# Moving splits, taps and copies in a chain of triangular solves (conv and RWKV mixer, one core)

## The chip, the cores and the metric

The kernel runs on one core of a Trainium2 chip. The metric is the device time of one execution in microseconds (us), from runs of the kernel before and the kernel after.

## The reference

Two blocks of two layers each transform an activation of 256 tokens by 1024 channels in float32. Every layer has two gated feed-forward halves of width 2816 around a mixer. The change lies in the mixer of the very first layer alone, which is computed once:

```python
p = h @ w_in                                  # 3232 columns: 1536 for the convolution, 1696 for RWKV
gate_b, gate_c, h_in = split(p_conv)
y_conv = gate_b * short_conv(gate_c * h_in)   # 3 taps over the tokens
...                                           # r, decay, k, v, a, b per head (8 heads of 64)
for t in tokens:                              # the scan, state S of 64x64 per head
    S = S * w_t + (S @ a_t) b_t + v_t k_t
    y_t = S @ r_t
...                                           # group norm, bonus, gate
return concat([y_conv, y_rwkv]) @ w_out
```

## The kernel before

Matrix products keep float32 accuracy by splitting each operand in two parts. A unit of weights of 512 KB is loaded into a slot of `raw_a` (four slots); ScalarE copies it into `hi_a` (`hi_unit`, line 345), VectorE subtracts to get `lo_a` (`lo_unit`, line 351), and TensorE multiplies three times. `split(n)` and `out_split(n)` emit the hi copy and the lo subtraction of unit n; `pair_products(s)` multiplies with units 2s and 2s+1, `evacuate(s)` copies the result out. The mixer has 13 pairs, units 0 to 25; units 26 and 27 are the first two of the eight units of the output weights, and `out_split(2, 3)` is units 28 and 29.

The scan is done in two chunks of 128 tokens, each cut in two blocks of 64, which gives four groups g of four heads for the solver. For each a triangular matrix has to be inverted. `matrices` (lines 1546 to 1548) copies the matrices out of PSUM on VectorE, twelve masked copies. Then come five levels, `level_products(l)`: TensorE makes y for the four groups (line 1574, after `level_masks(l)`, products on GpSimd, line 1559), ScalarE copies y out (1582), TensorE makes the corrections dx (lines 1596 and 1599), VectorE adds them to X (1609, in level 5 line 1611). `last_level` combines the two blocks (1624, 1639, 1650, 1659, 1666).

Between the levels stand eight fillers `products(c, j)` on TensorE (lines 1678 and 1680). Each waits until VectorE is done with the `keep_products` emitted before it (two masked copies, line 1690), since all use the same two banks:

```python
if "mm" in m:
    pe.wait_ge(dve_done, m["mm"])
```

`beside(c, j, ...)` puts a filler, one step of other work and the filler's keep into a level after y and before dx. The other work is the convolution: `conv_taps(i)`, i from 0 to 3 (one product, line 1385, and two multiply-adds, 1387), `conv_out` (1699), `conv_high` on ScalarE (1706) and `conv_low` on VectorE (1713). After the last level `token_rows` (1745) transposes, and `chunk_outputs` starts with line 1827, which waits for `conv_low`, and mixes the scan's products with the output projection (line 1766).

The order on each engine is the order in which the blocks are emitted: every engine has one queue and waits on semaphores. SP loads unit n when the lo part of unit n-4 is done.

Of the kernel before, what the change touches and what calls it, by code (L numbers as in the profile page):

```python
# [29 lines left out]
ALU = mybir.AluOpType  # L30
# [23 lines left out]
def build_program(nc, a, out, stop=None, start=None):  # L54

    ctx = ExitStack()
    with ctx:
# [969 lines left out]
        def conv_rwkv():  # L1027
# [20 lines left out]
            m = {}  # L1048
# [387 lines left out]
                m["rkrsum"] = head_sums(pe, bonus, 2)  # L1436
            pair_products(10)
            evacuate(9)
            split(23, 24, 25)

            @block.vector
            def _(dve):
# [12 lines left out]
            pair_products(11)  # L1455
            evacuate(10)
            conv_input(1)

            @block.vector
            def _(dve):  # L1460
# [21 lines left out]
            @block.scalar  # L1482
            def _(act):
                act.wait_ge(pe_done, m["vtok"])
                act.activation(vtok[:, 0, :], bank[0][:, :], ACT.Copy)
                m["vtoks"] = done("act", act.activation(vtok[:, 1, :], bank[1][:, :], ACT.Copy))

            @block.gpsimd
            def _(pool):
# [73 lines left out]
            def level_products(l, filler=None):  # L1563

                @block.tensor
                def _(pe):
                    for g in range(4):
                        pe.wait_ge(pool_done, m["c", l, g])
                        pe.wait_ge(dve_done, m["x", g])
                        if g >= 2:  # L1570
                            pe.wait_ge(act_done, chain["act"] + g - 1)
                        for h in range(4):
                            for q in parts:
                                ins = pe.matmul(bank[g % 2][q, h * 64:h * 64 + 64], ct[l % 2][q, g, h, :], XP[q, g, 0, h, :], start=True, stop=True)
                        m["y", l, g] = done("pe", ins)

                @block.scalar
                def _(act):
                    for g in range(4):
                        act.wait_ge(pe_done, m["y", l, g])  # L1580
                        src = bank[g % 2][:, 0:256].rearrange("p (h c) -> p h c", h=4)
                        m["ys", g] = done("act", act.activation(ysb[:, g, :, :], src, ACT.Copy))

                if filler:
                    filler()

                @block.tensor
                def _(pe):
                    if l == 1:
                        pe.wait_ge(act_done, m["a21"])  # L1590
                        pe.wait_ge(dve_done, m["x", 3])
                    for g in range(4):
                        pe.wait_ge(act_done, m["ys", g])
                        for h in range(4):
                            for q in parts:
                                pe.matmul(bank[2 + g][q, h * 64:h * 64 + 64], XP[q, g, 1, h, :], ysb[q, g, h, :],
                                          start=True, stop=True)
                            for q in parts:
                                ins = pe.matmul(bank[2 + g][q, 256 + h * 64:256 + h * 64 + 64], ysb[q, g, h, :], XP[q, g, 1, h, :],
                                                start=True, stop=True)  # L1600
                        m["dx", g] = done("pe", ins)

                @block.vector
                def _(dve):
                    for g in range(4):
                        dve.wait_ge(pe_done, m["dx", g])
                        new = bank[2 + g][:, :].rearrange("p (n h c) -> p n h c", n=2, h=4)
                        if l < 5:
                            m["x", g] = done("dve", dve.tensor_tensor(XP[:, g, :, :, :], new, XP[:, g, :, :, :], ALU.add))
                        else:  # L1610
                            m["low", g] = done("dve", dve.tensor_tensor(XP[0:64, g, 0, :, :], new[0:64, 0, :, :], XP[0:64, g, 0, :, :],
                                                                        ALU.add))

            def last_level(filler=None):
                lower, higher = parts

                @block.tensor
                def _(pe):
                    for g in range(4):
                        pe.wait_ge(dve_done, m["low", g])  # L1620
                        if g >= 2:
                            pe.wait_ge(act_done, chain["act"] + g - 1)
                        for h in range(4):
                            ins = pe.matmul(bank[g % 2][higher, h * 64:h * 64 + 64], a21T[lower, g, h, :], XP[lower, g, 0, h, :], start=True, stop=True)
                        m["y", 6, g] = done("pe", ins)

                @block.scalar
                def _(act):
                    for g in range(4):
                        act.wait_ge(pe_done, m["y", 6, g])  # L1630
                        src = bank[g % 2][higher, 0:256].rearrange("p (h c) -> p h c", h=4)
                        m["ys", g] = done("act", act.activation(ysb[higher, g, :, :], src, ACT.Copy))

                @block.vector
                def _(dve):
                    for g in range(4):
                        new = bank[2 + g][:, :].rearrange("p (n h c) -> p n h c", n=2, h=4)
                        for q in (higher, lower):
                            m["x", g] = done("dve", dve.tensor_tensor(XT[q, g, :, q], new[q, 1, :, :], XP[q, g, 1, :, :], ALU.add))

                if filler:
                    filler()

                @block.tensor
                def _(pe):
                    for g in range(4):
                        pe.wait_ge(act_done, m["ys", g])
                        pe.wait_ge(dve_done, m["x", g])
                        for h in range(4):
                            ins = pe.matmul(bank[2 + g][lower, h * 64:h * 64 + 64], ysb[higher, g, h, :], XT[higher, g, h, higher],  # L1650
                                            start=True, stop=True)
                        m["dx", g] = done("pe", ins)

                @block.scalar
                def _(act):
                    for g in (1, 3):
                        act.wait_ge(pe_done, m["dx", g])
                        src = bank[2 + g][lower, 0:256].rearrange("p (h c) -> p h c", h=4)
                        m["xt", g] = done("act", act.activation(XT[lower, g, :, higher], src, ACT.Copy))

                @block.vector
                def _(dve):
                    for g in (0, 2):
                        dve.wait_ge(pe_done, m["dx", g])
                        src = bank[2 + g][lower, 0:256].rearrange("p (h c) -> p h c", h=4)
                        m["xt", g] = done("dve", dve.tensor_copy(XT[lower, g, :, higher], src))
# [68 lines left out]
            def token_rows():  # L1735

                @block.tensor
                def _(pe):
                    pe.wait_ge(dve_done, m["mm"])
                    pe.wait_ge(dve_done, m["x", 3])  # L1740
                    for b, src in ((7, bt), (4, kt)):
                        if b == 4:
                            pe.wait_ge(dve_done, m["xt", 2])
                        for i in range(4):
                            ins = pe.transpose(bank[b][:, i * P:i * P + P], src[:, i, 0:P], ident[:, :])
                    m["bkt"] = done("pe", ins)
# [69 lines left out]
            def chunk_outputs(rows):  # L1816
# [3 lines left out]
                def _(pe):  # L1820
                    pe.wait_ge(act_done, m["conv_hi"])
                    pe.wait_ge(dve_done, m["conv_lo"])
                    pe.wait_ge(dve_done, m["xt", 2])
                    pe.wait_ge(act_done, m["xt", 3])
                    pe.wait_ge(act_done, m["zs"])
                    for e in range(8):
                        ins = pe.matmul(bank[5][:, e * 64:e * 64 + 64], XT[:, e // 4, e % 4, :], zs[:, e * 64:e * 64 + 64],
# [158 lines left out]
            rows = row_products(range(4), range(NT), True)  # L1986
            events = {}

            def beside(c, j, *work):

                def filler():
                    products(c, j)
                    for step, n in work:
                        step(n)
                    keep_products(c, j)
                return filler

            ab_products()
            evacuate(12)
            matrices()  # L2000
            level_masks(1)
            level_masks(2)
            products(0, 0)
            conv_taps(0)
            keep_products(0, 0)
            level_products(1, beside(1, 0, (conv_taps, 1)))
            level_masks(3)
            level_products(2, beside(0, 2, (conv_taps, 2)))
            level_masks(4)
            level_products(3, beside(0, 4, (conv_taps, 3)))  # L2010
            conv_out()
            level_masks(5)
            zero_rest()
            level_products(4, beside(0, 6))
            conv_high()
            products(1, 2)
            keep_products(1, 2)
            bonus_gate()
            level_products(5, beside(1, 4, (split, 26)))
            products(1, 6)  # L2020
            keep_products(1, 6)
            last_level(first_solve)
            split(27)
            conv_low()
            out_split(2, 3)
            token_rows()
            chunk_outputs(rows)
            center(0, (7, 7))
# [1190 lines left out]
```

## Time and profile before

| what | value |
|---|---|
| median of three runs | 2244.05 us |
| the three runs | 2242.73, 2244.05, 2253.75 us |
| the profiled execution | 2253.75 us |
| its span, first to last instruction | 2251.6 us |
| mean granted TensorE clock, share of full speed | 0.977 |
| PE, DVE, ACT, POOL busy | 95%, 69%, 54%, 8% |

PE is TensorE, PEld its weight loads, DVE VectorE, ACT ScalarE, POOL GpSimd, SP the engine that issues most loads. Times inside the execution count from the first instruction. The part that the change touches lies between 284 and 360 us. The rows of a timeline give start, duration, engine, line, operation, tiles and number of merged instructions; brackets hold the idle time before, with what ended it.

### The profile page before, as it was taken

The numbers are of one execution on the slowest core, as the hardware profiler recorded it, in microseconds if no ns is written. First come the engines' busy times: TensorE is split into PE (matmuls) and PEld (weight loads), VectorE is DVE, ScalarE is ACT, GpSimd is POOL, SyncE is SP. The second block draws the span as 40 slices with busy tenths as digits, with TensorE's granted clock in tenths as the row PEclk, the third lists the DMA queues.
The fourth block names the chain that finished last, engine by engine and source line by source line (L and its number), as shares of the span: only waits on it lengthen the run. The fifth ranks groups of instructions, "written<-read, shape, count | busy, mean of one in ns | idle before, by whom it ended". The sixth has DMA issues, their size and how long they took to land.

```text
span 2251.6 us, 36950 instructions
## 1 busy us (share of the span) xinstructions
PE 2147.3 (95%) x13279; PEld 1826.8 (81%) x13279; DVE 1560.0 (69%) x2475; ACT 1226.3 (54%) x1740; POOL 186.4 (8%) x192
## 2 busy tenths in 40 slices
PE   7999989999999988999999998899999999979996
PEld 6888888888888875888888887578878888967885
DVE  6766685777777674677777675687778765568775
ACT  6555723655555474655565546765556544426552
POOL 1001051000000030000000010010001002041000
PEclk9999999999999996999999999999999999989998
DMA  7664512666566440677566633157647664616762
GB/s 224 196 182 134 149 51 62 193 195 186 151 197 193 134 130 24 198 223 238 159 205 194 179 104 125 32 176 214 194 137 220 195 177 113 187 39 183 211 183 75
DMA packets 474480, 358.06 MB, mean 159 GB/s; under 512 B 13660, under 2 KB 440056, under 8 KB 474392
## 3 DMA queue, kind: packets, MB, share of 16 engines
q1 hardware_dynamic: 470112, 344.83, 52.1%
q0 software_dynamic: 3808, 11.83, 1.6%
q8 instruction: 60, 0.98, 0.2%
q10 hardware_dynamic: 472, 0.20, 0.0%
q14 instruction: 28, 0.23, 0.0%
HBM read 355.73 MB, written 1.07 MB: 158 GB/s over the span
## 4 chain that ended last, share of the span: by engine, by line
PE 87%; DVE 6%; ACT 5%; issue 1%; DMA 0%; ACTq 0%; POOL 0%; DVEq 0%; POOLq 0%
PE bank L931 29%; PE bank L957 21%; PE bank L933 15%; PE bank L478 6%; PE bank L428 5%; ACT arena L2749 1%; DVE lo_a L351 1%; PE bank L602 1%; PE bank L1161 1%; PE bank L585 1%; DVE stat L738 1%; DVE x_res L560 1%; PE bank L2382 1%; PE bank L2988 1%; PE bank L2381 1%
## 5 line engine op out<-in xcount | busy, mean ns | idle before, releaser
L931 PE MATMUL bank<-act_split,hi_a 128*128 128x512 f32 x2816 | 1002.2, 399 | 3.4 <-DVE act_split L637 3.4
L933 PE MATMUL bank<-act_split,lo_a 128*128 128x256 f32 x2816 | 790.2, 281 | 0.0
L351 DVE TENSOR_TENSOR lo_a<-raw_a,hi_a 128x1024 fp32r<-128x1024 f32 x484 | 578.3, 1234 | 155.6 <-ACT hi_a L345 152.6
L931 PEld LDWEIGHTS bank<-act_split,hi_a 128*128 128x128 f32 x2816 | 529.0, 188 | 134.1 <-issue 5.0
L345 ACT ACTIVATE hi_a<-raw_a 128x1024 fp32r<-128x1024 f32 x484 | 495.6, 1055 | 116.6 <-PE bank L933 56.9
L933 PEld LDWEIGHTS bank<-act_split,lo_a 128*128 128x128 f32 x2816 | 531.7, 189 | 7.0 <-issue 0.7
L899 DVE TENSOR_REDUCE hf<-bank 128x256 f32<-128x512 f32 x176 | 121.6, 691 | 311.4 <-PE bank L933 311.4
L868 ACT ACTIVATE hi_b<-raw_b 128x1024 fp32r<-128x1024 f32 x176 | 186.4, 1059 | 197.3 <-PE bank L957 197.2
L957 PE MATMUL bank<-hi_b,h_hi 128*128 128x512 f32 x704 | 276.6, 393 | 0.5
L957 PE MATMUL bank<-lo_b,h_hi 128*128 128x512 f32 x704 | 276.0, 392 | 0.0
L957 PE MATMUL bank<-hi_b,h_lo 128*128 128x512 f32 x704 | 274.0, 389 | 0.0
L870 ACT ACTIVATE sg<-sg 128x256 f32<-128x256 f32 x176 | 73.7, 418 | 340.1 <-DVE sg L897 340.1
L894 DVE TENSOR_TENSOR lo_b<-raw_b,hi_b 128x1024 fp32r<-128x1024 f32 x176 | 214.5, 1219 | 2.0 <-ACT hi_b L868 2.0
L957 PEld LDWEIGHTS bank<-hi_b,h_hi 128*128 128x128 f32 x704 | 132.1, 188 | 34.3 <-issue 3.6
L957 PEld LDWEIGHTS bank<-hi_b,h_lo 128*128 128x128 f32 x704 | 132.2, 188 | 29.1
L957 PEld LDWEIGHTS bank<-lo_b,h_hi 128*128 128x128 f32 x704 | 132.2, 188 | 21.0
L478 PE MATMUL bank<-hi_a,act_split 128*128 128x512 f32 (+3 forms) x464 | 132.5, 370 | 6.0 <-DVE act_split L3128 1.5
L897 DVE TENSOR_REDUCE sg<-bank 128x256 f32<-128x512 f32 x176 | 121.5, 690 | 23.7 <-PE bank L933 22.7
L428 PE MATMUL bank<-act_split,hi_a 128*128 128x256 f32 x640 | 117.8, 287 | 2.8 <-DVE act_split L832 2.8
L801 POOL TENSOR_TENSOR x_res<-xn,ln_g 128x1024 f32<-128x1024 f32 x12 | 31.0, 2587 | 980.1 <-PE bank L428 440.2
L345 ACT ACT_TABLE_LOAD x80 | 102.6, 1283 | 4.4 <-issue 1.3
L428 PEld LDWEIGHTS bank<-act_split,hi_a 128*128 128x128 f32 x640 | 100.5, 192 | 4.7 <-issue 4.7
(456 smaller groups left out, 2461.7 us busy)
## 6 DMA issues: line engine op xcount, KB each, us to landing
raw_a<-in_ffn_w_gate SPq DMA_DIRECT2D x176, 512.0 KB, 5.1
raw_a<-in_ffn_w_up SPq DMA_DIRECT2D x176, 512.0 KB, 6.1
raw_b<-in_ffn_w_down SPq DMA_DIRECT2D x176, 512.0 KB, 3.5
raw_a<-in_hgrn_w_in SPq DMA_DIRECT2D x32, 512.0 KB, 4.7
raw_a<-in_even_w_in SPq DMA_DIRECT2D x24, 512.0 KB, 4.3
raw_a<-in_nsa_w_in SPq DMA_DIRECT2D x16, 512.0 KB, 4.6
raw_a<-in_even_w_out SPq DMA_DIRECT2D x8, 512.0 KB, 4.2
raw_a<-in_odd_w_out SPq DMA_DIRECT2D x8, 512.0 KB, 4.3
```

Of the source, the lines that this page charges most:

```text
L345: act.activation(hi_a[:, slot, :], raw_a[:, slot, :], ACT.Copy).then_inc(a_hi_done, 1)
L351: dve.tensor_tensor(lo_a[:, slot, :], raw_a[:, slot, :], hi_a[:, slot, :].bitcast(F32), ALU.subtract).then_inc(a_lo_done, 1)
L428: ins = pe.matmul(bank[4 + s % 2][:, u * T:u * T + T], (hi_a, lo_a)[wp][:, n % 4, w], (act_hi, act_lo)[xp][:, k, :], start=(k == 0 and m = ...
L478: ins = pe.matmul(bank[b0 + 2 * t + h][:, 0:e - c], (act_hi, act_lo)[xp][:, k0 + k, t * P:t * P + P], (hi_a, lo_a)[wp][:, (A0 + k) % 4, c: ...
L868: act.activation(hi_b[:, slot, :], raw_b[:, slot, :], ACT.Copy).then_inc(b_hi_done, 1)
L870: act.activation(sg[:, s % 2, :], sg[:, s % 2, :], ACT.Silu).then_inc(silu_done, 1)
L894: dve.tensor_tensor(lo_b[:, slot, :], raw_b[:, slot, :], hi_b[:, slot, :].bitcast(F32), ALU.subtract).then_inc(b_lo_done, 1)
L897: dve.tensor_reduce(sg[:, s, :], both_parts(s, 0), AX.X, ALU.add).then_inc(gsum_done, 1)
L899: dve.tensor_reduce(hf[:, s, :], both_parts(s, 1), AX.X, ALU.add).then_inc(usum_done, 1)
L931: pe.matmul(parts[:, :].rearrange("p (m t) -> p m t", m=2), hi_a[:, n % 4, w], act_split[:, :, k, :], start=(k == 0), stop=False)
L933: return pe.matmul(parts[:, 0:T], lo_a[:, n % 4, w], act_hi[:, k, :], start=False, stop=(k == KC - 1))
L957: ins = pe.matmul(bank[2 * t + h][:, :], ht[:, s % 2, t * P:t * P + P], wt[:, slot, cols], start=(first and m == 0), stop=(last and m == 2))
```

## The change

Units 25, 26 and 27 are split in other places: 25 and 26 after pair 11's products are emitted, 27 after pair 12's. VectorE's part of 25 and 26 thereby comes behind the reciprocal and product of lines 1443 and 1444, and ahead of the lines 1463 to 1468 that end with `ar`. `conv_taps(0)` and `(1)` go ahead of `matrices`. In the levels each `keep_products` stands after the level's additions to X and no longer ahead of them. `out_split(2, 3)` goes from behind the last level to behind level 1, `conv_low` from there to behind level 5. The eight additions of line 1639 move from `last_level` into level 5, and the last level's first product waits for the last addition of its group; ScalarE's two copies of line 1659 go to VectorE, which makes all four.

```diff
             evacuate(9)
-            split(23, 24, 25)
+            split(23, 24)
...
             conv_input(1)
+            split(25, 26)
...
+            split(27)
+            conv_taps(0)
+            conv_taps(1)
...
                         else:
-                            m["low", g] = done("dve", dve.tensor_tensor(XP[0:64, g, 0, :, :], new[0:64, 0, :, :], XP[0:64, g, 0, :, :],
-                                                                        ALU.add))
+                            dve.tensor_tensor(XP[0:64, g, 0, :, :], new[0:64, 0, :, :], XP[0:64, g, 0, :, :], ALU.add)
+                            for q in parts:
+                                m["x", g] = done("dve", dve.tensor_tensor(XT[q, g, :, q], new[q, 1, :, :], XP[q, g, 1, :, :],
+                                                                          ALU.add))
...
-                        pe.wait_ge(dve_done, m["low", g])
+                        pe.wait_ge(dve_done, m["x", g])
...
-                @block.vector
-                def _(dve):
-                    for g in range(4):
-                        new = bank[2 + g][:, :].rearrange("p (n h c) -> p n h c", n=2, h=4)
-                        for q in (higher, lower):
-                            m["x", g] = done("dve", dve.tensor_tensor(XT[q, g, :, q], new[q, 1, :, :], XP[q, g, 1, :, :], ALU.add))
...
-                        pe.wait_ge(dve_done, m["x", g])
...
-                @block.scalar
-                def _(act):
-                    for g in (1, 3):
-                        act.wait_ge(pe_done, m["dx", g])
...
-                    for g in (0, 2):
+                    for g in range(4):
...
             products(0, 0)
-            conv_taps(0)
             keep_products(0, 0)
-            level_products(1, beside(1, 0, (conv_taps, 1)))
+            level_products(1, lambda: products(1, 0))
+            out_split(2, 3)
+            keep_products(1, 0)
             level_masks(3)
-            level_products(2, beside(0, 2, (conv_taps, 2)))
+            conv_taps(2)
+            level_products(2, lambda: products(0, 2))
+            keep_products(0, 2)
             level_masks(4)
-            level_products(3, beside(0, 4, (conv_taps, 3)))
+            conv_taps(3)
+            level_products(3, lambda: products(0, 4))
             conv_out()
+            keep_products(0, 4)
             level_masks(5)
             zero_rest()
-            level_products(4, beside(0, 6))
+            level_products(4, lambda: products(0, 6))
             conv_high()
+            keep_products(0, 6)
             products(1, 2)
             keep_products(1, 2)
             bonus_gate()
-            level_products(5, beside(1, 4, (split, 26)))
+            level_products(5, lambda: products(1, 4))
+            conv_low()
+            keep_products(1, 4)
             products(1, 6)
             keep_products(1, 6)
             last_level(first_solve)
-            split(27)
-            conv_low()
-            out_split(2, 3)
             token_rows()
             chunk_outputs(rows)
```

`token_rows` and `chunk_outputs` wait for the new last copy, `m["xt", 3]` on VectorE.

## Rows read from the trace of the kernel before

**Rows 1.** The page, part 4: the chain that ended last.
```profile
PE 87%; DVE 6%; ACT 5%; issue 1%; DMA 0%; ACTq 0%; POOL 0%; DVEq 0%; POOLq 0%
```

**Rows 2.** Stretches: PE busy (instructions), granted clock, DMA share, GB/s.
```profile
302.00:304.00 2.00, 1.00 (x36) 0.72 0.02 4
306.00:308.00 2.00, 1.50 (x60) 0.92 0.05 12
...
356.00:358.00 2.00, 0.83 (x5) 0.88 0.51 150
...
364.00:366.00 2.00, 2.00 (x32) 0.92 0.00 0
```

**Rows 3.** PE's waits, 285 to 390 us: total, times, longest.
```profile
PE bank L1512 <- DVE arena L1468: 3.4, 1, 3.4
PE bank L1827 <- issue: 2.8, 1, 2.8
PE bank L1678 <- ACT raw_b L1536: 1.3, 1, 1.3
```

**Rows 4.** Single lines: ns of one (min/median/max), first and last start.
```profile
L351 DVE TENSOR_TENSOR lo_a<-raw_a,hi_a x1: 2917/2917/2917, 291.5 to 291.5; 128x1024 fp32r<-128x1024 f32 x1
```
```profile
L1363 DVE SCALAR_TENSOR_TENSOR arena<-arena,pcol x4: 480/485/486, 269.9 to 271.5; 128x256 f32<-128x256 f32 x4
```

**Rows 5.** GpSimd's timeline.
```profile
290.83 2.53 POOL L1428 COPY arena<-sg 128x2048 f32<-128x2048 f32 x1
...
318.07 3.01 POOL L1559 TENSOR_TENSOR ln_g<-raw_b,prow 128x256 f32<-128x256 f32 x4 [2.34 <-PE bank L1574]
```

**Rows 6.** VectorE's timeline.
```profile
301.65 1.29 DVE L1468 SCALAR_TENSOR_TENSOR arena<-arena 128x512 f32<-128x512 f32 x2
305.19 0.44 DVE L1546 COPY_PREDICATED raw_b<-sg,bank 128x256 f32<-128x256 uint32 x1 [2.24 <-PE bank L1515]
...
309.17 0.40 DVE L1385 TENSOR_SCALAR arena<-arena,pcol 128x256 f32<-128x256 f32 x1
309.60 1.70 DVE L1387 SCALAR_TENSOR_TENSOR arena<-arena,pcol 128x256 f32<-128x256 f32 x2
311.60 1.06 DVE L1690 COPY_PREDICATED arena<-hf,bank 128x384 f32<-128x384 uint32 x2 [0.30 <-PE bank L1574]
...
338.38 0.69 DVE L1609 TENSOR_TENSOR arena<-bank,arena 128x512 f32<-128x512 f32 x1 [0.24 <-PE bank L1599]
...
348.30 3.60 DVE L1639 TENSOR_TENSOR arena<-bank,arena 64x256 f32<-64x256 f32 x8
...
355.85 1.22 DVE L1713 TENSOR_TENSOR act_split<-arena,act_split 128x1024 fp32r<-128x1024 f32 x1
356.98 2.35 DVE L351 TENSOR_TENSOR lo_a<-raw_a,hi_a 128x1024 fp32r<-128x1024 f32 x2
```

**Rows 7.** TensorE's timeline, the levels and what follows.
```profile
313.57 0.33 PE L1596 MATMUL bank<-xn,arena 64*64 64x64 f32 x4
...
319.67 0.70 PE L1678 MATMUL bank<-arena 64*128 64x256 f32 x4
...
334.38 0.33 PE L1596 MATMUL bank<-xn,arena 64*64 64x64 f32 x4
...
342.30 0.33 PE L1596 MATMUL bank<-xn,arena 64*64 64x64 f32 x4
...
346.18 0.70 PE L1678 MATMUL bank<-arena 64*128 64x256 f32 x4
...
357.17 0.78 PE L1827 MATMUL bank<-ln_g,arena 128*128 128x64 f32 x4 [2.83 <-issue]
```

**Rows 8.** TensorE's timeline: the projection among the solve's products.
```profile
357.70 0.78 PE L1766 MATMUL bank<-hi_a,act_split 128*128 128x512 f32 x1
...
358.98 0.77 PE L1766 MATMUL bank<-hi_a,act_split 128*128 128x512 f32 x1
...
366.62 0.48 PE L1766 MATMUL bank<-hi_a,act_split 128*128 128x512 f32 x1
...
367.30 0.48 PE L1766 MATMUL bank<-lo_a,act_split 128*128 128x512 f32 x1
```

More of the change, by code:

```diff
@@ L1652, in _ @@
                         m["dx", g] = done("pe", ins)
-                @block.scalar
-                def _(act):
-                    for g in (1, 3):
-                        act.wait_ge(pe_done, m["dx", g])
-                        src = bank[2 + g][lower, 0:256].rearrange("p (h c) -> p h c", h=4)
-                        m["xt", g] = done("act", act.activation(XT[lower, g, :, higher], src, ACT.Copy))
                 @block.vector
                 def _(dve):
-                    for g in (0, 2):
+                    for g in range(4):
                         dve.wait_ge(pe_done, m["dx", g])
@@ L1742, in _ @@
                         if b == 4:
-                            pe.wait_ge(dve_done, m["xt", 2])
+                            pe.wait_ge(dve_done, m["xt", 3])
                         for i in range(4):
@@ L1822, in _ @@
                     pe.wait_ge(dve_done, m["conv_lo"])
-                    pe.wait_ge(dve_done, m["xt", 2])
-                    pe.wait_ge(act_done, m["xt", 3])
+                    pe.wait_ge(dve_done, m["xt", 3])
                     pe.wait_ge(act_done, m["zs"])
@@ L1987, in conv_rwkv @@
             events = {}
[L1989 to L1996, printed above, removed]
             ab_products()
```

## The prediction

> **What bounds the kernel now.** I read the chain that ended last first: TensorE holds 87% of it [rows 1], so a microsecond counts only if TensorE waits for it or runs at the lower clock. The change touches one mixer, from 284 to 360 us of a span of 2251.6 us. Next come TensorE's waits there. The reader is to see that they are few: 3.4 us for `ar`, 1.3 us for ScalarE's copies ahead of the first filler, and 2.8 us ahead of line 1827 [rows 3]. The last is called "issue", but VectorE's `conv_low` ends at 355.85 + 1.22 = 357.07 us and line 1827 starts at 357.17 [rows 6, 7]: it is that wait. Third, the granted clock by stretches of 2 us. It leaves full speed for the lower level (1.2 GHz) after the 3.4 us gap and again after the 2.8 us gap, and holds after the gap of 1.3. From the shares at the edges (0.72: lower for 1.12 of 2 us; 0.92: 0.32; 0.88: 0.48) the first stretch lasts from 302.9 to 306.3 us, 3.4 us, the second from 357.5 to 364.3, 6.8 us, the windows between standing at half [rows 2]. At the lower clock a round of four solve products and one projection takes 1.28 us, at the full one 0.68 [rows 8]: of the 6.8 us, 6.8 x (1 - 0.68/1.28) = 3.2 us are loss. Last, the timelines of VectorE and TensorE through the levels. TensorE goes from level to level with no idle time that matters: dx at 313.57, y, then the next filler at 319.67, 6.1 us after dx began [rows 7]. VectorE has slack in it, and the question is what the new order does with that.
>
> **Up to level 1.** VectorE's subtraction of unit 25 leaves its place, where it took 2.92 us beside GpSimd's copy [rows 4, 5], and comes back later with unit 26, each 1.2 [rows 6]: net -0.5 us for `ar`, or up to +0.7 if GpSimd's last product is still there. TensorE waits some 1 us for unit 25 inside pair 12, and that much less for `ar`. I take 0. Behind `ar` (302.94) now stand unit 27 (1.2) and two taps ahead of the masked copies. A tap beside GpSimd takes 0.40 + 1.70 + 0.30 = 2.4 [rows 6]; a multiply-add of that shape with nothing beside it takes 0.485 and not 0.83 [rows 4]. GpSimd only clears memory then, so I take 0.40 + 2 x 0.485 + 0.3, 1.7 a tap: 1.2 + 3.4 = 4.6 us against the 2.25 that VectorE waited anyway (305.19 - 302.94) [rows 6], 2.4 late. The tap of 2.4 that stood between these copies and the first keep is gone. Level 1's dx starts where it did: **0**, between -0.6 and +2.1 (two taps at 2.4, `ar` 0.7 late).
>
> **The levels.** Now each filler waits for a keep that is queued behind the additions to X of the level before. Write D for the start of a level's dx. The last of the four additions starts at D + 4.0 (338.38 - 334.38) and takes 0.69, the two copies of a keep 1.06 [rows 6, 7].
>
> - Level 2: behind the additions stand the subtractions of units 28 and 29, 2.35 us [rows 6], then the keep: 4.7 + 2.35 + 1.06 = D + 8.1 where TensorE asks at D + 6.1. **+2.0**. The masks of a later level run on GpSimd just then, four products of 0.75 [rows 5]. What the two engines do to each other is in the 2.92 us row: it starts at 291.5, 0.7 us into a copy that ends at 293.36, and ends at 294.4, so it stood still until the copy was over [rows 4, 5]. If each subtraction is met by half a product on average, that is 2 x 0.375: I take **+0.75**, with 0 and, at 2.92 each, +3.5 as ends. The Trainium skill (SBUF — State Buffer, "SBUF: two separate sides") says that VectorE and GpSimd share a pair of ports which one holds for a whole instruction while the other is fully blocked. The 2.92 us agrees; by that rule alone the two would lose at most a whole product each, 1.5.
> - Level 3: the keep is ready at D + 5.8, before it is wanted. The taps end about when the first addition can begin. 0.
> - Level 4: `conv_out` (priced as `conv_low`, same size, 1.22) stands ahead of the keep: D + 4.7 + 1.22 + 1.06 = 7.0 against 6.1. **+0.9**.
> - After level 4 filler (1, 2) follows dx at once and was asked for at D + 3.9 (346.18 - 342.30) [rows 7]; its keep ends at D + 5.8. **+1.9**.
> - After level 5 the filler (1, 6) waits in TensorE's queue, ahead of the last level, for twelve additions, `conv_low` and a keep. The additions start at D + 1.2 (a quarter of dx) and go at 0.45 each (3.60 / 8): 1.2 + 5.4 + 1.22 + 1.06 = D + 8.9 against 3.9 [rows 6, 7]. **+5.0**, or 0.7 less if the four short additions overlap.
>
> Together filler (1, 6) comes 10.6 us later.
>
> **After the levels.** `conv_low` and the units are done by then: **-2.8**. Without that gap the lower clock after 357 goes too: **-3.2**. But the gap ahead of filler (1, 6) is 5.0 us, longer than both after which the clock fell. A stretch at half of 3.4 to 6.8 us costs 0.47 of itself, 1.6 to 3.2; I take **+2.3**, with 0 as the end if the small matmuls there run as fast either way. Dropping ScalarE's copies of line 1659 costs nothing: VectorE's four of 0.42 keep up with the products. From 364 us on TensorE is busy [rows 2] and holds the chain [rows 1], so the shift goes to the end.
>
> The sum is 0 + 2.0 + 0.75 + 0.9 + 1.9 + 5.0 - 2.8 - 3.2 + 2.3 = +6.9 us. The profiled execution of 2253.75 us (span 2251.6, 2.2 around it) would become 2260.7; it is the slowest of three, 9.7 above the median. On the median it is 2244.05 + 6.9 = **2251**.
>
> **The rivals.**
>
> *It gets faster.* The point is whether a keep is done when TensorE asks for line 1678. If VectorE's rows shrink in the new order, or additions and keeps overlap so that all new gaps together are below 6.0 us (2.8 + 3.2), the removed wait and its lost clock win; with no new gap at all it is 2244 - 6 = 2238. For it: the taps in the levels are inflated by GpSimd (0.83 against 0.485) [rows 4, 6]. Against it: all four gaps rest on queue order, and the largest two on additions that nothing inflates.
>
> *The clock falls inside the levels.* The gaps ahead of the fillers in levels 2 and 4 are about 2.7 and 2.0 us, between 1.3, where the clock held, and 2.8, where it fell. Each fall costs 1.6 to 3.2 us by the rows, two up to 6.4: 2253 to 2258. The Trainium skill (TensorE: Matmul & The Clock Gate, "HAM oscillation") warns of just this, that gaps which recur make each resumption start at the lower rate. Here it did so after two gaps of three [rows 2, 3]. Against it: the levels' matmuls are small and many, and what the clock costs them no row shows.
>
> *It does nothing.* The early gaps close (unit 28 and 29's subtractions unblocked, short additions) and the fall of the clock is free: +6.9 - 0.75 - 0.7 - 2.3 = +3, with the lower end of the first part 2246 to 2247.
>
> **How the numbers follow.** The forecast (+4 to +9) gets 0.53, the clock inside the levels 0.25, nothing (within 3) 0.14, faster 0.08. A measurement of this kernel tells about 0.5%, 11 us, from no change; its three runs lie 11 apart. Slower by more needs the second rival's upper half (+12 to +13), or two subtractions at 2.92 and the taps at 2.4 on top of the forecast: 0.15. Faster by more would need -11, beyond the -6 of the first rival, so only the scatter of the runs gives it: 0.03. Within: 0.82. The range reaches down to half of the first rival, 2242, and up to the second with blocked subtractions, 2260. The forecast's own range is 2248 to 2253.
>
> **What would show it.** In the profile after: line 1678 waits for line 1690 four times, of about 2.7, 0.9, 2.0 and 5.0 us; the wait ahead of line 1827 is gone; the clock is at full speed from that line on but at half after the longest gap; line 1512 starts about 303 us. The forecast is wrong if the keeps are done before TensorE asks, if the gap after level 5 is under 3 us, or if the clock falls in more places.

## The result and the profile after

The changed kernel takes 2260.9 us (median of four runs, 2258.5 to 2263.5), the one before 2246.2 in the runs beside it: 14.7 us apart. The ratio taken over the timed runs is 1.0069, 95% interval 1.0049 to 1.0091, or some 15.5 us. The forecast was +7. Its range ended at 2260.

The two profiled executions differ by less, 9.3 us of span, since the one of before was a long one: far behind the change, between 800 and 1200 us, its granted clock was 0.94, against 0.96 in the one of after. What the change does is better read at a fixed place behind it: the block of 24 products that ends the mixer (line 2053 before, 2039 after). Everything ahead of it hangs on the change and little else. Each kernel's view of that one line gives ns of one (min/median/max) and when the first and the last start, here for the 16 of the 24 that read `hi_a`; first the kernel before, then the one after.

```profile
L2053 PE MATMUL bank<-hi_a,act_split x16: 389/391/504, 394.9 to 400.1; 128*128 128x512 f32 x16
```
```profile
L2039 PE MATMUL bank<-hi_a,act_split x16: 387/389/496, 410.3 to 415.4; 128*128 128x512 f32 x16
```

The block comes 15.4 us later, as much as the whole measured difference. That is one execution of each kernel: the executions shown here reach the changed part up to 0.8 us early or late, so starts of the block compare to about that. TensorE's waits after, 284 to 400 us (total, times, longest):

```profile
PE bank L1669 <- DVE arena L1681: 9.9, 4, 4.6
PE bank L1578 <- POOL ln_b L1563: 1.8, 4, 0.8
PE bank L1516 <- DVE arena L1469: 1.7, 1, 1.7
...
```

Four waits for the keeps (line 1681) make 9.9 us, where the kernel before had one of 0.7. The wait for `ar` is half of what it was and the one ahead of the chunk outputs is gone [rows 3]. TensorE's timeline after, the rows that answer to [rows 7]:

```profile
313.17 0.33 PE L1600 MATMUL bank<-xn,arena 64*64 64x64 f32 x4
...
322.17 1.22 PE L1669 MATMUL bank<-arena 64*128 64x256 f32 x4 [2.86 <-DVE arena L1681]
...
339.56 0.70 PE L1669 MATMUL bank<-arena 64*128 64x256 f32 x4 [0.70 <-DVE arena L1681]
...
340.41 0.33 PE L1600 MATMUL bank<-xn,arena 64*64 64x64 f32 x4
...
346.11 0.70 PE L1669 MATMUL bank<-arena 64*128 64x256 f32 x4 [1.76 <-DVE arena L1681]
...
350.15 0.33 PE L1600 MATMUL bank<-xn,arena 64*64 64x64 f32 x4
...
358.66 0.92 PE L1669 MATMUL bank<-arena 64*128 64x256 f32 x4 [4.55 <-DVE arena L1681]
...
359.93 3.67 PE L1630 MATMUL bank<-arena,raw_b 64*64 64x64 f32 x32
363.53 3.67 PE L1803 MATMUL bank<-arena 128*128 128x64 f32 x16
367.14 3.67 PE L1648 MATMUL bank<-arena,xn 64*64 64x64 f32 x32
370.74 1.97 PE L1736 MATMUL bank<-ident,arena 128*128 128x128 f32 x8
372.50 0.95 PE L1817 MATMUL bank<-ln_g,arena 128*128 128x64 f32 x4
```

The stretches after (PE busy and instructions, granted clock, DMA share, GB/s), to be held against [rows 2]:

```profile
320.00:322.00 2.00, 0.00 (x0) 0.86 0.60 213
322.00:324.00 2.00, 1.83 (x12) 0.50 0.79 219
...
328.00:330.00 2.00, 2.00 (x70) 0.93 0.00 0
...
356.00:358.00 2.00, 0.00 (x0) 1.00 0.00 0
358.00:360.00 2.00, 1.34 (x9) 0.75 0.00 0
360.00:362.00 2.00, 2.00 (x20) 0.50 0.00 0
...
376.00:378.00 2.00, 2.00 (x8) 0.50 0.00 0
378.00:380.00 2.00, 2.00 (x22) 0.63 0.00 0
```

Two stretches at half: from 321.4 to 328.3, 6.8 us, and from 359.0 to 379.5, 20.5 us. The second holds the last level, the token rows and the first chunk outputs: the first solve (line 1803, 1812 before) takes 3.67 us where it took 2.00. The last level in the kernel before:

```profile
347.03 2.35 PE L1624 MATMUL bank<-arena,raw_b 64*64 64x64 f32 x32
349.31 2.00 PE L1812 MATMUL bank<-arena 128*128 128x64 f32 x16
351.24 2.08 PE L1650 MATMUL bank<-arena,xn 64*64 64x64 f32 x32
```

VectorE's timeline after shows what the keeps stood behind:

```profile
317.77 3.37 DVE L351 TENSOR_TENSOR lo_a<-raw_a,hi_a 128x1024 fp32r<-128x1024 f32 x2
321.07 1.04 DVE L1681 COPY_PREDICATED arena<-hf,bank 128x384 f32<-128x384 uint32 x2
...
351.35 0.42 DVE L1615 TENSOR_TENSOR arena<-bank,arena 64x256 f32<-64x256 f32 x1 [3.14 <-PE bank L1603]
...
355.40 0.86 DVE L1617 TENSOR_TENSOR arena<-bank,arena 64x256 f32<-64x256 f32 x2
356.30 1.23 DVE L1704 TENSOR_TENSOR act_split<-arena,act_split 128x1024 fp32r<-128x1024 f32 x1
357.56 1.05 DVE L1681 COPY_PREDICATED arena<-hf,bank 128x384 f32<-128x384 uint32 x2
```

### The profile page after: what moved, and what is told of

Same layout as the page of the kernel before. It is cut to its first block, busy times and chain, and to the rows that moved or that the text cites. A ratio compares the mean times of both kernels' runs of the same rounds, so it can differ in the third digit from the quotient of the medians.

```text
span 2260.9 us, 36946 instructions
## 1 busy us (share of the span) xinstructions
PE 2147.5 (95%) x13279; PEld 1830.1 (81%) x13279; DVE 1557.8 (69%) x2477; ACT 1226.1 (54%) x1738; POOL 185.3 (8%) x192
## 4 chain that ended last, share of the span: by engine, by line
PE 85%; DVE 8%; ACT 5%; issue 1%; DMA 1%; POOL 0%; DVEq 0%; ACTq 0%; POOLq 0%
PE bank L931 29%; PE bank L957 21%; PE bank L933 15%; PE bank L428 5%; PE bank L478 5%; DVE lo_a L351 2%; ACT arena L2735 1%; PE bank L602 1%; PE bank L1161 1%; PE bank L585 1%; DVE stat L738 1%; DVE x_res L560 1%; ACT hi_a L345 1%; PE bank L2974 1%; PE bank L1600 0%
```

## The experiments

The theory after the result: the queue order costs what the rows said, and the rest is the clock. The rival: the last level is slow for reasons of its own (waits for ScalarE and VectorE, the regrouped additions), and only the gaps count. The table gives each run's ratio to the kernel before and the start of the block.

| run | what differs | block, us | ratio (95% interval) |
|---|---|---|---|
| before | | 394.9 | 1 |
| after | the change | 410.3 | 1.0069 (1.0049 to 1.0091) |
| 1 | after, level 5's keep first | 401.5 | 1.0049 (1.0027 to 1.0070) |
| 2 | after, 18 matmuls in the gap | 403.2 | 1.0037 (1.0026 to 1.0048) |
| 3 | after, 9 matmuls in the gap | 400.3 | 1.0016 (1.0000 to 1.0032) |
| 4 | after, 16 matmuls behind the gap | 409.9 | 1.0097 (1.0076 to 1.0118) |
| 5 | after, units 28 and 29 back | 405.8 | 1.0046 (1.0030 to 1.0062) |
| 6 | after, three gaps filled | 398.6 | 1.0012 (0.9996 to 1.0028) |
| 7 | before, last level's part alone | 398.0 | 1.0018 (1.0001 to 1.0036) |
| 8 | before, conv_low moved alone | 388.8 | 0.9977 (0.9963 to 0.9991) |
| 9 | before, conv_low and early splits | 388.1 | 0.9976 (0.9964 to 0.9987) |

**1. Level 5's keep ahead of the additions.**

```diff
-            level_products(5, lambda: products(1, 4))
+            def level5_filler():
+                products(1, 4)
+                keep_products(1, 4)
+            level_products(5, level5_filler)
             conv_low()
-            keep_products(1, 4)
```

> Of the changed kernel only one thing is undone: level 5's two masked copies (the keep of filler (1, 4)) stand ahead of the twelve additions again; conv_low stays behind them. Theory: the 4.6 us gap ahead of filler (1, 6) goes, the clock does not fall there, and the stretch of 20 us at the lower clock goes with it. Small gaps of 1 to 1.5 us come in their place (last y behind the additions, first solve behind conv_low and a keep). The block of line 2039, which starts at 410.3 us in the changed kernel and at 394.9 in the one before, starts at 399 (397.5 to 401). Rival: the last level's products are slow because they wait for ScalarE and VectorE, whatever the clock, and only the gap is worth something: 408.

Block at 401.5, 8.8 us earlier, though only 4.6 of gap were removed: nearer to the theory. But it missed 399: the clock fell here too, later and for 10 us. The only wait near it is the one ahead of the first solve. The profiled execution is the shortest of its five: the ratio of the timed runs says 11.0 us over the kernel before, the block 6.6. First the row of TensorE's timeline, then its stretches (PE busy, granted clock, DMA share, GB/s):

```profile
357.36 3.27 PE L1803 MATMUL bank<-arena 128*128 128x64 f32 x16 [1.42 <-DVE arena L1681]
```
```profile
356.00:358.00 2.00, 0.64 (x5) 0.96 0.00 0
358.00:360.00 2.00, 2.00 (x12) 0.50 0.03 8
...
366.00:368.00 2.00, 2.00 (x11) 0.50 0.00 0
368.00:370.00 2.00, 2.00 (x14) 0.98 0.00 0
```

**2 and 3. Matmuls in the gap.** Both add constant products whose results nothing reads, n = 18 and n = 9.

```diff
             keep_products(1, 4)
+            @block.tensor
+            def _(pe):
+                for _ in range(n):
+                    pe.matmul(bank[0][:, 256:512], ident[:, :], level[:, 0:2, :], start=True, stop=True)
             products(1, 6)
```

> The changed kernel, with 18 matmuls of 128x256 of constants into an unused half bank put ahead of filler (1, 6), about 4 us that fill most of the 4.6 us gap; nothing reads them. Theory: the filler starts no earlier (358.7 us), but the clock stays full; the last level and the start of the chunk outputs run at full speed, some 5.7 us plus 3 us less, and the block of line 2039 starts at 401.6 (400 to 403.5) in place of 410.3. Rival, the length of the wait is all that counts: 410.3, or up to 1 later.

> The changed kernel with 9 matmuls of 128x256 in place of 18 ahead of filler (1, 6): they fill the first 2 us of the 4.6 us gap, 2.6 stay open. If the length of the open gap decides, as the gaps of 1.3 (held) and 2.8 (fell) of the kernel before suggest, the clock falls for this one too, and the block starts at 408 to 410.3; if what stands before the gap counts as well, the clock holds and the block starts at 402 to 404, as with the gap filled (403.2).

Each matmul takes 0.46 us, two records of 0.23, and not 0.22 as both expectations reckoned. So 18, 8.0 us of work, overran the gap by 3.4 us (block 403.2), and it is 9 that fill it, with 0.47 left open; a half-open gap was not tried. TensorE's timeline with 9:

```profile
353.00 4.15 PE L2013 MATMUL bank<-level,ident 128*128 128x256 f32 x18
357.62 0.70 PE L1669 MATMUL bank<-arena 64*128 64x256 f32 x4 [0.47 <-DVE arena L1681]
...
358.48 2.35 PE L1630 MATMUL bank<-arena,raw_b 64*64 64x64 f32 x32
360.75 2.00 PE L1803 MATMUL bank<-arena 128*128 128x64 f32 x16
362.68 2.08 PE L1648 MATMUL bank<-arena,xn 64*64 64x64 f32 x32
```

The filler still waits for VectorE; the last level then runs at the speed that it had in the kernel before (2.35 us, line 1624 there), and the block starts at 400.3, 10 us earlier with more work. From filler (1, 6) to the block it is 42.7 us here and 51.6 in the changed kernel: 8.9 us are the matmuls' doing, the rest comes from the levels ahead. The rival falls.

**4. The same matmuls behind the gap** (16, between filler (1, 6) and the last level).

> The changed kernel, with 16 matmuls of 128x256 of constants put behind filler (1, 6), where the clock has already fallen, and ahead of the last level; nothing reads them. At half they take about 6.9 us. Theory: the stretch at half lasted 20 us because what follows the gap are the last level's small products; back-to-back matmuls there bring the clock up within some 6 us, as dx did in level 2, so the rest runs at full: block of line 2039 at 408.7 (407 to 410.5), in spite of the added work, in place of 410.3, and the clock full from about 366. Rival, the stretch has its own length whatever runs in it: full from 378 as before, block at 413.5 to 415.

The matmuls in TensorE's timeline, and the stretches of this run:

```profile
358.66 9.52 PE L2014 MATMUL bank<-level,ident 128*128 128x256 f32 x32
```
```profile
360.00:362.00 2.00, 2.00 (x6) 0.50 0.00 0
362.00:364.00 2.00, 2.00 (x8) 0.64 0.00 0
364.00:366.00 2.00, 2.00 (x11) 1.00 0.00 0
```

The clock was back at 363.4, 4.8 us after the matmuls began, and the block starts at 409.9 in spite of 9.5 us of added work. In this execution, then, other work behind the gap ended the stretch after 6.8 us in place of 20.5. The timed runs do not bear it out: this kernel is 21.8 us slower than the one before, 6.8 more than its block says and 6.3 more than the changed kernel, which is nearer to the rival. The profiled execution is the shortest of five, 2257.9 us at a mean clock of 0.983; the other four took 2266.8 to 2272.0 at 0.974 to 0.978, and where they lost it no profile shows. That the work behind the gap sets the length of the stretch is therefore not shown.

**5. Units 28 and 29 back behind the last level.**

```diff
             level_products(1, lambda: products(1, 0))
-            out_split(2, 3)
             keep_products(1, 0)
...
             last_level(first_solve)
+            out_split(2, 3)
```

> The changed kernel with the splits of units 28 and 29 back behind the last level. Theory: level 2's keep is then ready before its filler is asked for, its gap of 2.9 us goes to nothing, and the fall of the clock in level 2 (6.5 us at half, 2.8 lost) does not happen: the block of line 2039 starts at 405 (404 to 406). Rival, the clock there costs nothing since the matmuls are small: only the gap comes back, 407.8.

Block at 405.8, 4.5 us earlier; the gap alone would have given 2.5. Level 2's wait is gone and the clock stays full there. This execution was 0.7 us late at the first product already, and had a fall of its own from 310.6 to 314.0; its level 1 dx starts 1.3 us later than the changed kernel's, which explains the rest to 405. Behind level 5 the gap (4.5 us) and its stretch at half (355.0 to 375.4, again 20.5 us) are there as in the changed kernel.

**6. All three long gaps filled.** As in 3, with 5 matmuls ahead of level 2's filler, 3 ahead of filler (1, 2) and 9 ahead of (1, 6); those in level 2 start when ScalarE's copies of y are done.

> The changed kernel with its three longest gaps filled, nothing else moved: 5 matmuls of 128x256 of constants ahead of level 2's filler, 3 ahead of filler (1, 2), 9 ahead of filler (1, 6), 0.46 us each; nothing reads them. Theory: the change's waits alone, without the clock, cost 394.9 - 0.4 (first part) + 2.9 + 0.8 + 1.9 + 4.6 (the waits for the keeps) - 2.8 - 3.2 (the wait for conv_low and its stretch at half) = 398.7 for the block that starts at 410.3 in the changed kernel (397.5 to 400.5), with the clock full from 316 to 400: of the change's 15.4 us some 11.6 are then the clock. Rival: the gaps cost in other ways than through the clock, 402 or later.

One long stretch of this run, from level 1 to past the block's start:

```profile
312.00:400.00 88.00, 85.39 (x1346) 1.00 0.12 38
```

Full clock throughout, and the block at 398.6, where the expectation's sum puts it at 398.7. That sum is not of waits alone, since its -3.2 is lower clock that the kernel before pays. So the change without any lower clock of its own would cost 3.7 us: some 7 of waits, less the 3.2. The other 11.7 of the 15.4 us are lower clock in the changed kernel. Set against the kernel before, which pays the 3.2 itself, the clock costs some 8.5 us more and the waits some 7.

The timed runs agree. Their mean granted clock over the whole execution is 0.976 for the changed kernel (13 executions), 0.977 to 0.978 in runs 1, 4, 5 and 7, 0.982 to 0.983 in runs 2, 3 and 6, whose longest gap is filled, and 0.979 to 0.981 in the kernel before and in run 8, 0.982 in run 9.

**7. The last level's part alone, in the kernel before.** `level_products`, `last_level` and the waits for `xt` as changed; the rest as before.

> The kernel before with only the last level's part of the change: the eight additions move into level 5 behind the four short ones, the last level's products wait for the last addition of their group, and VectorE makes all four last copies; keeps, splits and conv_low stay. Theory: this part is nearly free, since filler (1, 6) no longer waits: its keep comes behind twelve additions, some 0.5 to 1.5 us late for the first solve; block of line 2053 at 394.9 to 396.5. Rival, the regrouping itself lengthens the last level by more than 3 us, whether by the additions or by a clock that falls there: 398 or later.

The wait of the last level's first product (total, times, longest), and the stretches:

```profile
PE bank L1626 <- DVE arena L1613: 1.1, 2, 0.6
```
```profile
346.00:348.00 2.00, 1.66 (x24) 1.00 0.20 80
348.00:350.00 2.00, 1.23 (x13) 0.84 0.00 0
350.00:352.00 2.00, 2.00 (x13) 0.50 0.03 8
...
364.00:366.00 2.00, 2.00 (x9) 0.50 0.84 322
366.00:368.00 2.00, 2.00 (x28) 0.89 0.08 33
```

Block at 398.0, the rival's edge. The regrouped additions hold the last level up by two waits of 0.55 us and no more, and yet the clock fell, from 349.4 to 366.4. I had called this part nearly free. Counted from filler (1, 6), which starts 0.5 us earlier here than in the kernel before, the cost is 3.6 us.

**8 and 9. conv_low alone, and with the early splits.** In 8, `beside(1, 4, (split, 26))` becomes `beside(1, 4, (lambda n: conv_low(), 0), (split, 26))` and the later `conv_low()` goes. In 9 the kernel before gets `split(25, 26)`, `split(27)` and taps 0 and 1 where the change has them, and `conv_low` in level 5 in place of `split(26)`.

> The kernel before with one thing moved: conv_low stands in level 5, ahead of unit 26's subtraction, and no longer behind the last level; the splits stay where they were. Theory: the 2.8 us that line 1827 waited were conv_low's alone, the lower clock after it came from that gap, and both go: line 2053's block starts at 388.9 (388 to 390) in place of 394.9, as when the early splits come with it (388.1 there, with the first part 0.7 earlier). Rival: line 1827's round then waits for unit 26 or 27, whose subtractions end at 344 and 356: 392 to 395.

> The kernel before, with its order in the levels (keeps ahead of the additions, last level's additions where they were), but with the changed kernel's early splits of units 25 to 27, with taps 0 and 1 ahead of the masked copies, and with conv_low put into level 5 ahead of the keep, where VectorE stands idle. Theory: the 2.8 us gap ahead of the chunk outputs and the lower clock after it (3.2 us lost) both go, and no new gap comes: line 2053's block starts at 388.5 (387.5 to 390) in place of 394.9, and the ratio to the kernel before is 0.997. Rival, something else is late ahead of the chunk outputs: 393 to 395, ratio 1.000.

Both expectations held: 388.8 and 388.1, and both kernels beat the one before by some 0.23%. `conv_low` runs in level 5 while VectorE is idle, no gap is left ahead of the chunk outputs, and the clock is full from 308 us on. `conv_low` in VectorE's timeline of run 8:

```profile
339.73 2.07 DVE L1713 TENSOR_TENSOR act_split<-arena,act_split 128x1024 fp32r<-128x1024 f32 x1
```

The early splits and taps add at most 0.7 us in one execution, and nothing that the timed runs can tell.

## Why the prediction was wrong

The measured places against the forecast's own steps, from the timelines of both kernels:

| step | forecast, us | measured, us |
|---|---|---|
| up to level 1's dx | 0 | -0.4 (313.57 to 313.17) |
| level 2, wait | +2.75 | +2.9 (319.67 to 322.17, from -0.4) |
| level 2, clock | 0 | +2.8 |
| level 4, wait | +0.9 | +0.7 |
| filler (1, 2) | +1.9 | +1.8 (level 5's dx 342.30 to 350.15, +7.85) |
| filler (1, 6) | +5.0 | +4.6 (346.18 to 358.66, +12.5) |
| wait for conv_low | -2.8 | -2.8 |
| clock from filler (1, 6) to line 1817 | +2.3 | +5.7 (13.8 us for 8.15 of work) |
| clock in the chunk outputs | -3.2 | 0 |
| sum | +6.9 | +15.3 (the block: +15.4) |

The queue steps held to within half a microsecond each: which waits would come, in which places, and how long. The two subtractions in level 2 took 3.37 us where two take 2.35, 1.0 lost to GpSimd; that lies between the 0.75 that I took and the 1.5 that I had worked out, from this case's rows, by the rule of the Trainium skill (SBUF — State Buffer, "SBUF: two separate sides").

What failed is the step "after the levels": the stretch at half after the 5 us gap was priced at the lengths of the two stretches of the kernel before, 3.4 to 6.8 us. It lasted 20.5. I carried a length over from stretches in which other work ran: the dense pairs of line 1512, and the projection's 512 column products. Behind this gap came the last level and the token rows, 13.5 us at half without a rise (11 of them products of 64 columns), and then the same chunk outputs as before, some 7 us into which the clock rose, as it had the first time. So the -3.2 was never collected and the +2.3 was 5.7. Run 3 shows that this is the clock and no other wait, and run 6 that waits and clock add up. Why the stretch was so long stays open. Narrow products alone are not the reason: in level 2 the clock rose at 328.3 in the middle of the products of dx, of 64 columns too, though more closely packed (four in 0.117 us at the full clock, where line 1624 has 32 in 2.35). In run 1 the clock rose 2.1 us into the chunk outputs and not 7.

The second miss is smaller: the fall in level 2 was given 0.25 as a rival, and its price, +2.8, was within the 1.6 to 3.2 stated. (The gap of 2.0 that the rival puts in level 4 is the one ahead of filler (1, 2); level 4's own had been 0.9.) It happened in the profiled execution, and after the same gap of 2.9 us in those of runs 1, 2 and 4. It did not happen in the execution of run 3, where the clock fell at 345 instead, after a gap of 1.75 us through which the four others had held it. Run 3's stretches:

```profile
322.00:324.00 2.00, 1.29 (x22) 1.00 0.65 213
...
344.00:346.00 2.00, 2.00 (x36) 0.75 0.00 0
```

The code up to there is the same in all five, so whether the clock falls differs between executions, and a forecast has to carry it as a chance for every gap.

The reading "dropping ScalarE's copies costs nothing" stands only for the copies; the regrouping beside it, which the sum counted only in the wait of filler (1, 6), costs over 3 us by itself (run 7).

The Trainium skill (TensorE: Matmul & The Clock Gate, "What's actually happening") says that the throttled state is the default and that activity releases it. The trace of run 4 agrees, where 4.8 us of 128x256 matmuls brought the clock back. In the changed kernel it did not come back through 13.5 us that the profile shows as busy without a break, so a busy row alone does not tell when it will. That rule speaks of the release, and my sum had asked only about the fall.

## What to carry to other kernels

Price a new gap ahead of TensorE as the gap plus a stretch at half, and do not carry the length of the stretch over from places where other work runs: here it went from 3.4 to 20.5 us, the longest ahead of a serial part of small products. Look for a step that TensorE waits for at the end of a serial part and move it into a place where its engine idles (here `conv_low`: 0.23%); do not put it ahead of what TensorE asks for next. Where a gap can't be closed, a few useless matmuls in it gave 8.9 us back (run 3), and they ran in time that TensorE would have waited.

## What the runs showed of the hardware

- The clock fell after two waits of 0.55 us among the last level's products (run 7), after one of 1.42 (run 1), and held through 2.86 in run 3, though it fell at the same wait in four other executions. In the kernel before the last level's products, with no wait, kept the full clock. The length of the gap alone did not decide.
- A stretch at half ended after 3.4 to 6.8 us among the products of dx (level 2, in four executions), and after 20.5, in two executions, where the last level stood behind the gap (the changed kernel and run 5).
- At half, the solve's small products took 1.8 times as long (3.67 for 2.00 us at line 1803; dx, 64 columns, 0.213 for 0.117 us per step of four), so smallness is no shelter from the clock.
- A 128x256 matmul of float32 shows as two records of 0.23 us at the full clock (18 for 9 in run 3), which both expectations of runs 2 and 3 had missed.
